# Differential attention in another order, four seams, and the compressed scores in one product a head

## The edit

The compressed keys' high part `kcH` (held twice) and low part `kcL` become one tile `kc` with the two parts side by side. One product a head makes 32 scores with either part, and VectorE adds the two when it scales and masks: four passes a block of queries in place of two. In differential attention the weight halves' conversions, the low parts of the output's activations, the products of the output projection and the last tail stand at other places, and the first projection of values waits for its own bank alone. Three adaptive modulation products go ahead of a weight half on VectorE, and small products behind the first maximum. The flattening of the compression's values goes from ScalarE (16 instructions) to GpSimd (one), the first GELU behind two weight halves. At the end of the sparse attention the output projection's first half is converted earlier, its low part in two pieces, and TensorE waits there for seven of eight low parts, and for the eighth at the fourth block of output rows.

```diff
@@ tile_mm
+                        if (a, j, kk, m) == (29, 0, 0, 3):
+                            pe.wait_ge(y_lo, 8 + 8)
@@ v_steps and the tables of differential attention
-                return b, () if hq < 2 else range(4 * (hq - 2), 4 * (hq - 1))
+                return b, (range(0, 2), range(2, 4), (), range(4, 8))[hq]
...
-        PART = [2, 4, 5, 6]
-        LATE_TAIL = {4: 1, 5: 3, 6: 7, 7: 8}
-        HI_AT = {4 * NT - 6: 10, 4 * NT - 4: 11, PAIRS - 6: 12, PAIRS + 2: 13}
-        LO_AT = {10: 4 * NT - 5, 11: 4 * NT - 3, 12: PAIRS - 5, 13: PAIRS + 3}
+        PART = [3, 4, 5, 6]
+        LATE_TAIL = {4: 1, 5: 2, 6: 7, 7: 8}
+        HI_AT = {4 * NT - 7: 10, 4 * NT - 4: 11, PAIRS - 7: 12, PAIRS + 2: 13}
+        LO_AT = {10: 4 * NT - 6, 11: 4 * NT - 3, 12: PAIRS - 6, 13: PAIRS + 3}
@@ diff_pe
             scores(0)
+            pe.wait_ge(acc_free[1], 4 * 1 + 1)
+            v_block(0, range(KC))
             pe.wait_ge(acc_free[1], 4 * 2)
-            v_block(0, range(KC))
...
-                if v == PAIRS - 1:
+                if 2 <= v < PAIRS + 2:
+                    values(v - 2)
+                if v == PAIRS:
                     pe.wait_ge(s_max, 2 * PAIRS)
                     pe.wait_ge(w_lo, 12 + 1)
                     out_block(0, (0, 1))
-                if v == PAIRS:
-                    out_block(1, (0, 1))
-                if 2 <= v < PAIRS + 2:
-                    values(v - 2)
...
                     out_block(0, (2, 3))
-                    out_block(1, (2, 3))
+                    out_block(1, range(4))
                     out_block(2, range(4))
+                if v == PAIRS + 5:
                     out_block(3, range(4)).then_inc(half_used, 1)
@@ diff_dve
             bias_max(0)
+            then(dve)
             v_out(0)
...
-                if PAIRS - 3 <= v <= PAIRS:
-                    part(v - (PAIRS - 3))
+                for c in {PAIRS - 1: (0,), PAIRS: (1, 2), PAIRS + 1: (3,)}.get(v, ()):
+                    part(c)
@@ act_first
-                for m in range(4):
+                for m in range(4) if a < 3 else (2, 0, 1, 3):
+                    if (a, m) == (3, 0):
+                        hi(act, 9)
...
-            hi(act, 9)
             diff_act(act)
@@ dve_first
-                if n >= 1:
+                if 1 <= n < 7:
                     lo(dve, n + 2)
                 for k in range(3):
                     ada_dve(dve, 16 + 3 * n + k)
+            lo(dve, 9)
...
-            mod_cols(dve, 16, 24, 0)
-            mod_scale(dve, 32, ("mlp_norm", 0))
-            diff_dve(dve)
+            diff_dve(dve, lambda e: (mod_cols(e, 16, 24, 0), mod_scale(e, 32, ("mlp_norm", 0))))
@@ the flattening, and its place on ScalarE
-        def flat_act(act):
-            act.wait_ge(par2_in, 64)
-            for l in range(16):
...
+        def pool_second(pool):
+            pool.wait_ge(par2_in, 64)
+            pool.wait_ge(acc_free[0], 4 * 13)
+            pool.wait_ge(half_used, N_B0)
...
+            pool.tensor_tensor(fF[:, :, :].rearrange("p l (g n) -> p l g n", g=GRP), src, pos,
+                               ALU.add).then_inc(f_raw, 1)
@@ nsa_pe, c_scores
-                    pe.matmul(bank[:, 6 + hd % 2, (hd // 2) * 32:(hd // 2) * 32 + 160], q_stack(hd, i),
-                              sb["kcH"][:, :, :].rearrange("p r n -> p (r n)")[:, g * 32:g * 32 + 160],
-                              start=True, stop=False)
-                    last = pe.matmul(o, q_stack(hd, i), sb["kcL"][:, g * 32:(g + 1) * 32], start=False, stop=True)
+                    last = pe.matmul(bank[:, 6 + hd % 2, (hd // 2) * 64:(hd // 2 + 1) * 64]
+                                     .rearrange("p (r n) -> p r n", r=2), q_stack(hd, i),
+                                     sb["kc"][:, :, g * 32:(g + 1) * 32], start=True, stop=True)
@@ nsa_dve, c_mask
-                for e in range(2):
-                    dve.scalar_tensor_tensor(
...
+                for r in range(2):
+                    for e in range(2):
+                        part = bank[:, 6 + e, :].rearrange("p (h r n) -> p r h n", r=2, n=32)[:, r]
...
+                        dve.scalar_tensor_tensor(out=s2[:, e], in0=part, scalar=SCALE, in1=to, op0=ALU.mult,
+                                                 op1=ALU.add).then_inc(x_s, 1)
@@ nsa_dve and nsa_act, the output projection's first half
-                if u == UN - 1:
-                    lo(dve, HALF0["b_out"])
+                if u in (UN - 4, UN - 3):
+                    dve.wait_ge(n_mm, UN - 2)
+                    lo_part(dve, HALF0["b_out"], u - (UN - 4))
...
-                if u == UN - 2:
-                    act.wait_ge(n_mm, UN)
+                if u == UN - 5:
+                    act.wait_ge(n_mm, UN - 4)
                     hi(act, HALF0["b_out"])
@@ act_second
-            flat_act(act)
             hi(act, N_C1)
-            gelu_act(act, 0)
             hi(act, N_C1 + 1)
@@ dve_second
-            gelu_dve(dve, 0)
             lo(dve, N_C1 + 1)
             lo(dve, N_B1)
+            gelu_dve(dve, 0)
@@ pe_second
             fill(pe, bank[:, 0, :], 3)
-            pe.wait_ge(y_lo, 8 + 8)
+            pe.wait_ge(y_lo, 8 + 7)
             tile_mm(pe, 29, HALF0["b_out"])
```

More of the change, by code:

```diff
@@ L272, in place @@
     t("vblk", [P, GRP, 4 * HD], "misc", 8320)
-    t("kcH", [P, 2, P], "ada", 16 * K, F32R)
+    t("kc", [P, 2, P], "ada", 16 * K, F32R)
     t("xF0", [P, 2 * P], "ada", 16 * K)
     t("xF1", [P, 2 * P], "misc", 8320 + 3 * K)
-    s("kcL", [P, P], F32R)
     t("gate", [P, NT, HEADS, 3], "misc", 12928)
@@ L863, in diff_pe, with diff_dve @@
                     out_block(0, (2, 3))
-                    out_block(1, (2, 3))
+                    out_block(1, range(4))
                     out_block(2, range(4))
+                if v == PAIRS + 5:
                     out_block(3, range(4)).then_inc(half_used, 1)
         sq = sb["sqA"]
-        def diff_dve(dve):
+        def diff_dve(dve, then):
             dve.wait_ge(bt_in, 16)
@@ L1020, in diff_act @@
                     hi(act, HI_AT[v])
-                if PAIRS - 4 <= v <= PAIRS - 1:
-                    part(v - (PAIRS - 4))
                 for e in range(PHASES):
@@ L1027, in diff_act @@
                         tail(e)
+                if PAIRS - 4 <= v <= PAIRS - 1:
+                    part(v - (PAIRS - 4))
         hid_hi, hid_sq, hid_lo = sem("hid_hi"), sem("hid_sq"), sem("hid_lo")
@@ L1481, in spread @@
                 act.activation(dst[HD:P, s, g + 1, 0:T - shift], o[HD:P, shift:T], ACT.Copy).then_inc(freed, 1)
-        def flat_act(act):
-            act.wait_ge(par2_in, 64)
-            for l in range(16):
[L1487 to L1491, removed]
+        def pool_second(pool):
+            pool.wait_ge(par2_in, 64)
+            pool.wait_ge(acc_free[0], 4 * 13)
+            pool.wait_ge(half_used, N_B0)
+            src = bass.AP(tensor=kv2[:, :, :, :].tensor, offset=kv2[:, 1, 0, 0:1].offset,
+                          ap=[kv2[:, :, :, :].ap[0], [2, 16], [T, GRP], [16, NCMP]])
+            pos = sb["pos"][:, 1, :].rearrange("p (l o q) -> p l o q", o=1, q=1).to_broadcast([P, 16, GRP, NCMP])
+            pool.tensor_tensor(fF[:, :, :].rearrange("p l (g n) -> p l g n", g=GRP), src, pos,
+                               ALU.add).then_inc(f_raw, 1)
         def flat_dve(dve, s, mid=None):
@@ L1547, in gelu_dve @@
             dve.wait_ge(c_ev, s + 1)
+            if s == 1:
+                dve.wait_ge(c_y, n)
             dve.tensor_tensor(t, g, g, ALU.mult).then_inc(c_y, 1)
@@ L1624, in program @@
         n_w, n_o, n_sum = sem("n_w"), sem("n_o"), sem("n_sum")
-        x_mm, x_s, x_m, x_sub, x_exp, x_sum, x_w, x_t, x_pt = (sem(n) for n in (
-            "x_mm", "x_s", "x_m", "x_sub", "x_exp", "x_sum", "x_w", "x_t", "x_pt"))
+        x_mm, x_s, x_sub, x_exp, x_sum, x_w, x_t, x_pt = (sem(n) for n in (
+            "x_mm", "x_s", "x_sub", "x_exp", "x_sum", "x_w", "x_t", "x_pt"))
         sB, pB, ptB, oB, cx, wr, cmask = (sb[n] for n in ("sB", "pB", "ptB", "oB", "cx", "wr", "cmask"))
@@ L1655, in q_stack, with q_hi_act @@
             return qs[hd // 8][:, hd % 8, i * P:(i + 1) * P]
-        def q_hi_act(act, a, mid=None):
+        def q_hi_act(act, a, mid):
             for m in range(4):
-                if m == 1 and mid:
-                    mid(act)
+                if m in mid:
+                    mid[m](act)
                 o = bank[:, 4 * (a % 2) + m, :]
@@ L1755, in c_scores @@
                 for hd in heads:
-                    o, g = bank[:, 6 + hd % 2, (hd // 2) * 32:(hd // 2 + 1) * 32], hd // 4
-                    pe.matmul(bank[:, 6 + hd % 2, (hd // 2) * 32:(hd // 2) * 32 + 160], q_stack(hd, i),
-                              sb["kcH"][:, :, :].rearrange("p r n -> p (r n)")[:, g * 32:g * 32 + 160],
-                              start=True, stop=False)
-                    last = pe.matmul(o, q_stack(hd, i), sb["kcL"][:, g * 32:(g + 1) * 32], start=False, stop=True)
```

(33 more changed lines are left out.)

## The program it belongs to

```python
def diff_attention(h, w_in, w_out, lam, subln, rel_bias, layer_idx):
...
        p = jax.nn.softmax(s, axis=-1)
        a = p[:, :, 0] - lam_full * p[:, :, 1]
        return jnp.einsum('bhqk,bkhe->bqhe', a.astype(v.dtype), v)
...
    o = rms_norm(o, subln) * (1 - lam_init)
    return o.reshape(B, T, H * 2 * d) @ w_out

def nsa_shared_kv(h, w_kv, cmp_pos, cmp_w1, cmp_w2):
...
    blocks = kv[0:2][:, :, :, idx] + cmp_pos[:, None, None, None]
    flat = blocks.reshape(2, B, G, n_cmp, CMP_LEN * d)
    hid = jax.nn.gelu(jnp.einsum('sbgnf,sfh->sbgnh', flat, cmp_w1))
    cmp = jnp.einsum('sbgnh,shd->sbgnd', hid, cmp_w2)

def nsa_attention(...):
...
        s_c = jnp.einsum('bqgrd,bgnd->bgrqn', qi, k_cmp,
                         preferred_element_type=jnp.float32) * scale
        valid_c = cmp_end[None, :] <= q_pos[:, None]
        p_c = jax.nn.softmax(jnp.where(valid_c, s_c, NEG), axis=-1) * valid_c
        o_c = jnp.einsum('bgrqn,bgnd->bqgrd', p_c.astype(v_cmp.dtype), v_cmp)
```

## Where the time went without the edit

| what | before |
|---|---|
| median of three runs | 1990.95 us (1990.55 to 1999.24) |
| profiled execution, its time and its span | 1989.92 us, 1988.1 us |
| TensorE busy | 1930.6 us (97%) |
| VectorE busy | 1161.2 us (58%) |
| ScalarE busy | 861.6 us (43%) |
| GpSimd busy | 0.2 us |
| granted clock, 120 to 130 us | 0.83 |
| granted clock, 226 to 234 us and 234 to 240 us | 0.91 and 0.84 |
| granted clock, 800 to 900 us | 0.98 |
| VectorE, scale and mask of compressed scores (L1863) | 8 of 417 ns each |
| ScalarE, flattening of the values (L1489), on the chain from 728.18 to 734.6 us | 6.2 us |

### One profiled run, no edit

The page is one execution under the profiler, slowest core; times in us unless marked ns, Lnnn a source line. Parts: engine busy times, 40 slices in busy tenths (PEclk is TensorE's granted clock), DMA queues, the critical chain, the costliest instruction groups (busy, mean ns, idle before and its releaser), DMA issues.

```text
span 1988.1 us, 24798 instructions
## 1 busy us (share of the span) xinstructions
PE 1930.6 (97%) x9508; PEld 1597.8 (80%) x9508; DVE 1161.2 (58%) x2054; ACT 861.6 (43%) x1387; POOL 0.2 (0%) x4
## 2 busy tenths in 40 slices
PE   5999999999999999999999999999999999999999
PEld 4877678888887888889888888888877888787987
DVE  7667776565657476666554343336753554766564
ACT  3346633132223564556533222234444534667453
POOL 0000000000000000000000000000000000000000
PEclk9999999999999999999999999999999999999999
DMA  9831055545454231000122222222221231241021
GB/s 358 315 150 43 31 205 212 199 181 211 174 205 148 104 108 64 1 1 2 55 82 105 90 105 84 105 88 103 85 85 64 77 141 64 85 149 64 1 96 64
DMA packets 42379, 223.89 MB, mean 113 GB/s; under 512 B 4476, under 2 KB 5244, under 8 KB 23854
## 3 DMA queue, kind: packets, MB, share of 16 engines
q1 hardware_dynamic: 41906, 222.37, 30.4%
q10 hardware_dynamic: 380, 0.28, 0.1%
HBM read 219.45 MB, written 3.19 MB: 112 GB/s over the span
## 4 chain that ended last, share of the span: by engine, by line
PE 87%; DVE 7%; ACT 3%; issue 1%; DMA 1%; SPq 0%; DVEq 0%; ACTq 0%
PE bank L435 24%; PE bank L437 23%; PE bank L436 23%; PE bank L1740 3%; PE bank L1710 1%; PE bank L3009 1%; DVE wL L412 1%; PE bank L1699 1%; PE bank L796 1%; PE bank L2343 1%; PE bank L1701 1%; DVE ada L1374 1%; PE bank L538 1%; DMA adab<-ada_d 1%; PE bank L816 1%
## 5 line engine op out<-in xcount | busy, mean ns | idle before, releaser
L435 PE MATMUL bank<-hH,wH 128*128 128x512 f32 x1280 | 502.4, 393 | 3.5 <-DVE hL L931 1.6
L437 PE MATMUL bank<-hH,wL 128*128 128x512 f32 x1280 | 498.8, 390 | 0.0
L436 PE MATMUL bank<-hL,wH 128*128 128x512 f32 x1280 | 498.6, 390 | 0.0
L1076 ACT ACTIVATE wH<-raw 128x2048 fp32r<-128x2048 f32 x64 | 122.7, 1917 | 463.1 <-PE bank L437 463.1
L1121 DVE TENSOR_TENSOR wL<-raw,wH 128x2048 fp32r<-128x2048 f32 x64 | 146.6, 2290 | 268.5 <-ACT wH L1076 268.5
L435 PEld LDWEIGHTS bank<-hH,wH 128*128 128x128 f32 x1280 | 240.5, 188 | 55.0 <-issue 1.9
L436 PEld LDWEIGHTS bank<-hL,wH 128*128 128x128 f32 x1280 | 240.6, 188 | 50.3 <-issue 1.0
L437 PEld LDWEIGHTS bank<-hH,wL 128*128 128x128 f32 x1280 | 240.5, 188 | 50.4
L412 DVE TENSOR_TENSOR wL<-raw,wH 128x2048 fp32r<-128x2048 f32 x72 | 164.8, 2289 | 157.3 <-ACT wH L407 156.9
L407 ACT ACTIVATE wH<-raw 128x2048 fp32r<-128x2048 f32 x76 | 145.4, 1913 | 193.0 <-PE bank L437 169.3
L436 PE MATMUL bank<-aL,wH 128*128 128x512 f32 x512 | 199.2, 389 | 0.0
(11 more groups left out here) (386 smaller groups left out, 2678.0 us busy)
## 6 DMA issues: line engine op xcount, KB each, us to landing
raw<-wts_d SPq DMA_DIRECT2D x140, 1024.0 KB, 4.9
adab<-ada_d SPq DMA_DIRECT2D x72, 512.0 KB, 5.8
adac<-ada_d SPq DMA_DIRECT2D x24, 512.0 KB, 6.3
ada<-ada_d SPq DMA_DIRECT2D x3, 2048.0 KB, 26.7
bt<-bias_rows SPq DMA_DIRECT2D x1, 4096.0 KB, 16.0
ada<-ada_d SPq DMA_DIRECT2D x2, 1024.0 KB, 11.6
x<-x_d SPq DMA_DIRECT2D x1, 2048.0 KB, 12.7
peF<-ple_d SPq DMA_DIRECT2D x2, 1024.0 KB, 5.6
```

Source lines behind the costliest of these rows:

```text
L435: pe.matmul(o, l[0], r[0], start=start, stop=False)
L436: pe.matmul(o, l[0], r[1], start=False, stop=False)
L437: return pe.matmul(o, l[1], r[0], start=False, stop=stop)
L1076: act.activation(wH[:, n % 2, :], raw[:, n % 2, :], ACT.Copy).then_inc(w_hi, 1)
```

## Timing with the edit

Change in run time: -0.21%.

The changed kernel takes 1985.87 us (median of 19 runs, 1980.0 to 1990.14), the kernel before, timed again beside it, 1990.13 us (19 runs, 1986.18 to 1999.24). The ratio is 0.9979, with a 95% interval of 0.9972 to 0.9987: faster by 0.2%, or some 4 us where 11 were forecast. The profiled execution took 1987.13 us, its span is 1985.3 us. In the kernel before the sparse attention ends at 979.4 us, not at the 950 given ahead. Both kernels spread over several microseconds, and the spread follows the granted clock: of the changed kernel's runs the two at 1980.0 and 1980.07 us had a mean clock of 0.999, those of 1989.44 to 1990.14 us one of 0.993.

A forecast was written before the change was run, and what follows sets the result against it. TensorE, busy for 97% of the span, was taken to set the time. Terms 5.8 + 1.5 + 0.9 + 3.5 = 11.7 us, less some turned into other waits, gave about 11 us: 1980 us, range 1972 to 1987.

The forecast's parts named there:

- The flattening on GpSimd: At the compression: GpSimd takes the flattening off ScalarE, worth 1.5 us.
- its unlikely slower end: At the compression: GpSimd's strided pass slows VectorE, holding the second compression by 6 us; with other losses 1996 us; slower 0.03.
- The idle time that the move was meant to win: At the compression: TensorE idle for 2.0 of 20 us, behind ScalarE's flattening and the weight halves.
- The order of differential attention: Differential attention's start and end: shorter TensorE waits and 1 us of clock back, 5.8 us in all.
- the last low part's wait: End of differential attention: output block kept back behind the last transposes covers all of TensorE's 1.6 us wait.
- the mix's: End of differential attention: lighter VectorE steps ahead of the last mixes take half of TensorE's 2.3 us wait.
- its start: Start of differential attention: freed bank and earlier weight halves give about 2 us; modulation products fill VectorE's idle time.
- the key copies' wait: Start of differential attention: TensorE's 1.7 us wait, among the named waits that the order should act on.
- The compressed scores in one product: Sparse attention: one product of 64 columns saves 0.115 us a head, 5.5 us for 48 heads; 3.5 kept.
- The 2 us set aside for VectorE's added passes: Sparse attention: two more VectorE passes a block, 3.4 us in all, of which 2 taken off the product's gain.
- The earlier half at the end of the sparse attention and the shorter wait: End of the sparse attention: earlier half for the output projection and the shorter wait give 0.9 us.
- a gain of 1 us: Differential attention: stalls come with a lowered clock, 0.83 at the start, 0.91 and 0.84 at the end; 1 us back.

## Review

### Why the prediction was wrong

The forecast was a sum of 11.7 us and a time of 1980 us; 1985.87 was measured, a gain of 4.3 by the medians. The main cause that the runs tie to one edit is GpSimd's single long instruction for the flattening of the compression's values: it held up a VectorE product that TensorE needed, and cost 2.85 us where a gain of 1.5 was forecast. A lower clock took back a similar amount, and what lowers it is not shown. The gains that the sum counted on elsewhere are there, and two of them are larger than it said.

- *The flattening on GpSimd, forecast as a gain of 1.5 us: the step that failed.* The forecast knew that GpSimd's pass might slow VectorE beside it, but used that only for its unlikely slower end and put it at nothing in the sum. GpSimd's instruction of 4.59 us started 0.21 us ahead of a VectorE product on the way to the query projection; the product took 4.93 us in place of 0.75, and TensorE stood 2.55 us. The stretch from the first MLP product to the sparse scores grew from 497.5 to 500.3 us. With the same instruction cut into 16 pieces that stretch took 497.45 us, 2.85 less; with the flattening on ScalarE it took 498.65, 1.65 less, and the same 1.65 less once more in a second pair of kernels, both with the output projection's half converted late. By the medians of all runs the difference is larger, 1982.18 us (pieces) and 1981.65 (ScalarE) against 1985.87, and 1981.7 against 1984.69 in the second pair, but these contain differences in clock: spans multiplied by their mean clock, an estimate, give 3.3 us for the pieces and 1.3 and 2.0 for ScalarE. So the one instruction cost about 3 us against pieces and 1.3 to 2 us against ScalarE.
- *The idle time that the move was meant to win was there.* Between the kernel with the flattening on ScalarE and the one with pieces the stretch falls by 1.2 us, near the 1.5 forecast. What the forecast left out is the other edit at this place: the first GELU stands behind two weight halves, and TensorE waits 1.4 to 1.5 us for its result in all five kernels with that order and in none of the three without. The stretch with the new order and ScalarE is 1.15 us longer than before the change. That the GELU's place is the reason is argued from these waits; it was not undone by itself. A gain of 1.2 us, less 1.15 for the GELU's place and 2.85 for the hold, makes the 2.8 us lost.
- *The order of differential attention, forecast as 5.8 us.* Right in kind, and the size is within the scatter. TensorE reached the MLP 4.05 us earlier in the profiled execution, 3.9 with the order alone, and 6.6 and 6.8 in two other kernels with the new order; the two executions with the old one differ by 0.4. The start of the span already differs from one execution to the next: in front of the first products, whose code the change leaves alone, TensorE waited 0.9 us before and 2.4 in the changed kernel, and 0.3 and 0.8 in the two that reached the MLP earliest. At the end of differential attention the last low part's wait of 1.6 us is gone, as forecast, the mix's fell from 2.3 to 1.8, the clock of 230 to 240 us rose from 0.83 to 1.00, which is worth 1.7 us, and the waits for the maximum, which the sum did not have, fell from 2.9 to 0.4. At its start, where 2 us were forecast, little was won: the key copies' wait fell from 1.7 to 0.3 us, but TensorE then stood 2.0 us for the weight half that had been put behind the modulation products, and 1.0 for the values' copy, and 120 to 130 us still ran at 0.87.
- *The compressed scores in one product, forecast as 3.5 us net.* Under-sized. The product takes 0.112 us a head (forecast 0.105) in place of 0.223. The 2 us set aside for VectorE's added passes were hardly spent: alone, on the kernel before, the product made the sparse stage 4.8 us shorter at full clock, and the kernel took 1983.97 us against 1988.75.
- *The earlier half at the end of the sparse attention and the shorter wait, forecast as 0.9 us.* In TensorE's time they gave at least that. The part behind the sparse stage is 0.7 us shorter than before (1008.7 to 1008.0), and undoing the early half lengthens the stage at full clock from 184.7 to 185.7 us, or from 185.1 to 185.7 with the flattening on ScalarE. The small waits that the half was meant for went, 1.9 us of them, but its second piece on VectorE delayed an output sum and made one wait of 2.1 us. In the profiled execution the clock fell to 0.85 and 0.64 in the 20 us behind it, which took 5.1 us; the stage, 5.9 us shorter without its clock losses, kept 0.8.
- *The clock was counted once, as a gain of 1 us.* The forecast saw no place where the change might lose. Over its 19 runs the changed kernel's mean clock was 0.9956, or 8.8 us below full speed; that of the kernel before was 0.9976 in one set of 19 runs and 0.9965 in another of 11, or 4.8 and 7.1 us. So the clock took 1.7 to 4.0 us more than before, and without it the change is worth about 7 us (1975.1 against 1982.0 to 1982.7, the estimate of spans times clock). Two places come into question. Of three profiled kernels with the early half, all with the wait of 2.1 us, two had the low clock behind it and one had not; of five without it none had. And of the six kernels with the new product of the scores, all with a wait of 2.0 us for the first maximum of the sparse attention, four had a low clock at 780 to 800 us; the two without it, with a wait of 1.3 us, had not. How much of the lower mean clock is due to either stays open: undoing the half moved the median by only 1.2 us, within the intervals.

In the profiled pair the distance from 11.7 to 2.75 us is made up of 4.3 us in the compression, 5.1 of clock in the sparse stage and 1.75 in the order, less 2.2 that the sparse stage and the part behind it gave above the forecast. The range of 1972 to 1987 held the time; that it did owes nothing to its reasons, as the lock in the compression was priced only in the case that it did not expect.

### What to carry to other kernels

Before a pass goes to GpSimd, look at what VectorE does at that moment: here one long GpSimd instruction just ahead of a VectorE product with two large SBUF inputs held that product for the whole of it, and TensorE needed the product. On ScalarE the same work took 6.5 us and cost less. If a pass has to be on GpSimd, cut it into pieces: with 16 of them this stretch was the shortest of the three. And when conversions are moved earlier, look at which short operation queues behind them: waits of 1.1 and 0.8 us became one of 2.1, and in two of three profiled kernels the clock fell behind it.

### What the runs showed of the hardware

- A VectorE product blocked by GpSimd shows no idle time before it, but a longer duration: 4.93 us for a 128x512 pass of 0.75. A group's mean hides it; the timeline shows it.
- Both sides pay: in 16 pieces of 124 elements the same GpSimd work lasted 19.55 us and not 4.59, with one piece of 3.73 us, while VectorE's products rose from 0.75 to between 0.82 and 0.95 us.
- A product of 64 columns in fp32r and one of 65 in fp32 are issued at about the same pace, 0.112 and 0.105 us, and a pair of 160 and 32 columns takes 0.22. Among these short products the number of them set the time, not their columns.
- The time of the changed kernel moved by 10 us from run to run (1980.0 to 1990.14) with its mean clock between 0.999 and 0.993, more than the change is worth. A comparison of single runs could have come out either way; the stretch between two fixed instructions repeated to 0.1 us.
